# Encoder layer on 8 cores: new order at the beginning, for the root row and at the end, and six weight units cast from float32 twice

## The edit

- Beginning: `VA` is requested directly behind `KA`, and the table constants behind it; two of the four bias pieces wait until the third unit has landed; the token rows of block 2 and the remaining tables move some steps back.
- Root row: for block 3 alone (`J_XT`) the read-back `RB` moves from step 7 to step 9, the two last token chunks from steps 3 and 6 to steps 6 and 7, and the multiplications `M` from steps 9, 11, 13, 15 to steps 14, 15, 15, 16.
- End: the gates of the last block are computed ahead of the products, with their tanh results in eight places of `XT` that are free by then; the first three output tiles begin on six of the eight chunks of `mT`; the last two norms have their own columns for sums, and three of the last stores go out from SyncE's queue and no longer from GpSimd's.
- Weights: `H4` to `H7`, `OUT0` and `OUT1` are cast from float32 at their first and their second use (blocks 0 and 1) and stored as bfloat16 behind the second.

```diff
 NW = 4
...
     if J_XT <= j <= n_tb:
-        for si, item in ((1, ("SQ", j, 2)), (2, ("XQ", j, 3)), (4, ("SQ", j, 3)), (4, ("RS", j)), (5, ("RW", j)), (7, ("RB", j))):
+        late = j == J_XT
+        for si, item in ((1, ("SQ", j, 2)), (2, ("XQ", j, 3)), (4, ("SQ", j, 3)), (4, ("RS", j)), (5, ("RW", j)), (9 if late else 7, ("RB", j))):
             out.setdefault(si, []).append(item)
         for c in range(4):
-            out.setdefault((0, 2, 3, 6)[c], []).append(("XT", j, c))
-            out.setdefault(9 + 2 * c, []).append(("M", j, c))
+            out.setdefault((0, 2, 6, 7)[c] if late else (0, 2, 3, 6)[c], []).append(("XT", j, c))
+            out.setdefault((14, 15, 15, 16)[c] if late else 9 + 2 * c, []).append(("M", j, c))
     j = k + 3
...
-    order += [("tables", 2), ("tables", 5)] + four("X", 2)
+    order += [("tables", 2), ("tables", 5)]
     lagging = []
     turns = []
...
+                o = 3 if k == 0 else 0
                 norms.setdefault(o + 1 + 3 * t, []).append(("NS", k + 2, t))
                 norms.setdefault(o + 2 + 3 * t, []).append(("NC", k + 2, t))
         if k == 0:
-            norms.setdefault(0, []).append(("bias", 2))
-            norms.setdefault(1, []).append(("bias", 3))
+            for i in range(4):
+                norms.setdefault(1 + i // 2, []).append(("X", 2, i))
+            norms.setdefault(2, []).append(("bias", 2))
+            norms.setdefault(3, []).append(("bias", 3))
             for i, piece in enumerate((6, 9, 7, 10, 8, 11)):
-                norms.setdefault(1 + i, []).append(("tables", piece))
+                norms.setdefault(3 + i, []).append(("tables", piece))
         total = sum(weight(f) for f in fills)
         done = 0.0
         n_na = 16
...
-            if f[0] == "T" and si < (14 if k == 0 else 12):
+            if f[0] == "T" and si < (15 if k == 0 else 12):
...
-        value_step()
-        order.append(last.pop(0))
-    order += [w[1] for w in turns] + last + out_items(n_tb - 1)
+    gates = [it for it in last if it[0] == "G"]
+    products = [it for it in last if it[0] == "P"]
+    value_step()
+    order += gates[0:2]
+    value_step()
+    order += gates[2:6] + [w[1] for w in turns] + gates[6:7]
+    for n, it in enumerate(products):
+        order += [it] + gates[7 + n:8 + n]
+    order += out_items(n_tb - 1)
     out = []
...
-    first = [nm not in [u[0] for u in units[:j]] for j, (nm, k) in enumerate(units)]
-    n_early = first.index(False)
-    assert sum(first) == len(UNITS)
+    use = [[u[0] for u in units[:j]].count(nm) for j, (nm, k) in enumerate(units)]
+    kept = [u == (nm in SECOND) for (nm, k), u in zip(units, use)]
+    cast = [u <= (nm in SECOND) for (nm, k), u in zip(units, use)]
+    n_early = cast.index(False)
+    assert sum(kept) == len(UNITS)
...
+    def y_sums(i):
+
+        return SM_END + 4 * (i % 2) if i >= n_own - 2 else SM_Y + 4 * (i % 2)
+
+    def th_place(i):
+
+        item = C.th_item[i]
+        if item[0] == "G" and item[1] == n_tb - 1:
+            return 2 + (2 * item[2] + item[3]) % 8
+        return i % 2
+
+    def th_tile(i):
+        n = th_place(i)
+        return th[:, n, :] if n < 2 else XT_f[:, (n - 2) * 512:(n - 1) * 512]
+
     def th_taken(i):
-        item = C.th_item[i]
+
+        same = [j for j in range(i) if th_place(j) == th_place(i)]
+        if not same:
+            return None
+        item = C.th_item[same[-1]]
         if item[0] == "Z":
             return s_sz, C.sz[item]
...
             j = C.unit[unit_of(item)]
-            if first[j]:
-                e.wait_ge(d_wc[units[j][0]], 16)
+            if cast[j]:
+                e.wait_ge(d_wc[units[j][0]], 16 * (use[j] + 1))
             else:
-                e.wait_ge(d_wb[j % NW], 16 * sum(not first[i] for i in range(j % NW, j + 1, NW)))
+                e.wait_ge(d_wb[j % NW], 16 * sum(not cast[i] for i in range(j % NW, j + 1, NW)))
             return weights(j % NW, units[j][0])
...
+
+        def outputs(item, a, b):
+            _, k, t, half = item
+            w = unit_of_work(item)
+            bank = bank_of(item) if a == 0 else MM[C.fill[item] % NMM]
+            for kc in range(a, b):
+                m = e.matmul(bank[:, :], lhsT=mT[:, kc, t * 128:(t + 1) * 128], rhs=w[:, kc, :], start=(kc == 0),
+                             stop=(kc == 7))
+            if b == 8:
+                m.then_inc(s_fill, 1)
...
-                t = item[2]
-                w = unit_of_work(item)
-                bank = bank_of(item)
-                for kc in range(8):
-                    if t == 0 and item[3] == 0 and kc >= 5:
-                        e.wait_ge(s_mT, 8 * k + kc + 1)
-                    m = e.matmul(bank[:, :], lhsT=mT[:, kc, t * 128:(t + 1) * 128], rhs=w[:, kc, :], start=(kc == 0),
-                                 stop=(kc == 7))
-                m.then_inc(s_fill, 1)
+                n = 2 * item[2] + item[3]
+                if k < n_tb - 1:
+                    if n == 0:
+                        e.wait_ge(s_mT, 8 * (k + 1))
+                    outputs(item, 0, 8)
+                elif n == 0:
+                    begun = [("Y", k, 0, 0), ("Y", k, 0, 1), ("Y", k, 1, 0)]
+                    e.wait_ge(s_mT, 8 * k + 6)
+                    for it in begun:
+                        outputs(it, 0, 6)
+                    e.wait_ge(s_mT, 8 * k + 8)
+                    for it in begun:
+                        outputs(it, 6, 8)
+                elif n >= 3:
+                    outputs(item, 0, 8)
             elif what == "turn":
                 turn(item)
...
-                if i >= 2:
-                    e.wait_ge(*th_taken(i - 2))
-                e.activation(out=th[:, i % 2, :], in_=bank[:, :], func=AF.Tanh, scale=0.5).then_inc(s_th, 1)
+                taken = th_taken(i)
+                if taken:
+                    e.wait_ge(*taken)
+                if th_place(i) >= 2:
+                    e.wait_ge(s_hT, C.hT["H", n_tb, 7])
+                e.activation(out=th_tile(i), in_=bank[:, :], func=AF.Tanh, scale=0.5).then_inc(s_th, 1)
             elif what == "Y":
                 t, half = item[2], item[3]
                 i = 4 * k + t
-                sy = SM_Y + 4 * (t % 2)
+                sy = y_sums(i)
                 bank = filled(item)
                 if i >= 2:
...
-                if first[j - NW]:
+                if kept[j - NW]:
...
+        after = {C.unit_end[units[j - NW]] - 1: j for j in range(NW, len(units)) if cast[j]}
         e.memset(small[:, SM_MH:SM_MH + 1], -0.5).then_inc(s_memset, 1)
...
+                    load_direct(1)
+                    e.wait_ge(d_wc[units[1][0]], 16)
                     e.dma_start(out=cbh[:, 0:N_CB], in_=cst[:, N_CA:N_CA + N_CB]).then_inc(d_cb, 16)
-                    load_direct(1)
                 if k == 1 and t == 3:
                     load_direct(2)
...
         for xi in range(NXR):
-            e.wait_ge(d_y[xi], 16 * len(range(xi, n_own - 1, NXR)))
+            e.wait_ge(d_y[xi], 16 * len(range(xi, n_own - 4, NXR)))
     def sp_prog(e):
         def store_unit(j):
             nm = units[j][0]
-            e.wait_ge(d_wc[nm], 16)
+            e.wait_ge(d_wc[nm], 16 * (use[j] + 1))
...
         def load_unit(j):
             nm, k = units[j]
-            if not first[j]:
+            if not cast[j]:
                 e.wait_ge(s_fill, C.unit_end[units[j - NW]])
-                if first[j - NW]:
+                if kept[j - NW]:
                     e.wait_ge(d_cv[units[j - NW][0]], 16)
-                if k <= 2:
+                if k <= 3:
                     e.wait_ge(d_cv[nm], 16)
                 e.dma_start(out=wbuf[:, j % NW, 0:8 * U_W[nm]], in_=w_bf[nm]).then_inc(d_wb[j % NW], 16)
-            if j > 0 and first[j - 1]:
+            if j > 0 and kept[j - 1]:
                 store_unit(j - 1)
...
+            if n == 2:
+                e.wait_ge(d_wc[units[2][0]], 16)
             e.dma_start(out=rp[i], in_=rpbx[:, i, :]).then_inc(d_rp[n], 16)
-        e.wait_ge(d_wc[units[2][0]], 16)
         for j in range(n_early + 3):
...
+        for i in range(n_own - 4, n_own - 1):
+            e.wait_ge(s_xo, i + 1)
+            e.dma_start(out=y[i * 128:(i + 1) * 128, :], in_=xr[:, i % NXR, :]).then_inc(d_ye, 16)
         e.wait_ge(s_xo, n_own)
         e.dma_start(out=y[(n_own - 1) * 128:, 0:512], in_=xr[:, (n_own - 1) % NXR, 0:512]).then_inc(d_yl[0], 16)
         e.wait_ge(d_yl[0], 16)
+        e.wait_ge(d_ye, 16 * 3)
```

More of the change, by code:

```diff
@@ L18 @@
 NW = 4
+SECOND = ["H%d" % f for f in range(4, 8)] + ["OUT0", "OUT1"]
 NPT = 3
@@ L158, in work_order @@
             for t in range(4):
-                o = 2 if k == 0 else 0
+                o = 3 if k == 0 else 0
                 norms.setdefault(o + 1 + 3 * t, []).append(("NS", k + 2, t))
@@ L204, in work_order @@
     last = h_items(n_tb - 1)
-    for i in range(LAG):
-        value_step()
-        order.append(last.pop(0))
-    order += [w[1] for w in turns] + last + out_items(n_tb - 1)
```

(19 more changed lines are left out.)

## What the kernel has to compute

```python
def encoder_layer(x, c, w_ada, b_ada, g_pre, g_post, w_in, na_rpb, sw_sink, w_pa, w_pb, w_out):
    ada = jnp.einsum('bd,de->be', jax.nn.silu(c), w_ada) + b_ada
    shift, scale, gate = jnp.split(ada[:, None, :], 3, axis=-1)
    h = rms_norm(x, g_pre) * (1 + scale) + shift
    proj = jnp.einsum('bsd,de->bse', h, w_in)
    qa, ka, va, za, qb, kb, vb, zb, ga, gb = jnp.split(proj, cuts, axis=-1)
    oa = neighbourhood_attention(qa, ka, va, na_rpb) * jax.nn.silu(za)     # 8 heads, 8 x 16 tokens around each
    ob = sliding_window_attention(qb, kb, vb, sw_sink) * jax.nn.silu(zb)   # |t-s| <= 128, ALiBi, sink
    merged = (jax.nn.sigmoid(ga) * jnp.einsum('bse,ed->bsd', oa, w_pa)
              + jax.nn.sigmoid(gb) * jnp.einsum('bse,ed->bsd', ob, w_pb))
    y = jnp.einsum('bsd,de->bse', merged, w_out)
    return x + gate * rms_norm(y, g_post)
```

## The kernel as it stood

| | before |
|---|---|
| time, median of 3 runs | 2554.34 us |
| profiled execution, own time | 2575.91 us |
| its span, slowest core | 2574.3 us |
| spans of the 8 cores | 2545.7 to 2574.3 us |
| granted TensorE clock, cores 0 to 3 / 4 to 7 | 0.993 to 0.995 / 0.979 to 0.983 |
| busy: PE, DVE, ACT, POOL | 2505.6, 1527.3, 1273.0, 420.8 us |
| DMA moved | 511.75 MB |

### Profiler output for the unedited kernel

One profiled execution on the slowest core, in us unless ns is written; L12 is line 12 of the kernel. 1 busy time (PEld: TensorE's weight loads), 2 busy tenths in 40 slices (PEclk: granted clock), 3 DMA queues, 4 the chain that ended last, 5 costly groups with the idle time before them and its releaser, 6 DMA issues.

```text
span 2574.3 us, 57240 instructions; the slowest of 8 cores (2545.7 to 2574.3 us)
## 1 busy us (share of the span) xinstructions
PE 2505.6 (97%) x18512; PEld 1313.0 (51%) x18512; DVE 1527.3 (59%) x2874; ACT 1273.0 (49%) x2108; POOL 420.8 (16%) x565
## 2 busy tenths in 40 slices
PE   4999999999999999999999999999999999999998
PEld 1453554644555545555544556445546455555443
DVE  1655555667555566665556667555557575555773
ACT  3553545555454545454545454545555554544442
POOL 1002120211111111212121212120212111111122
PEclk8999999999999999999999999999999999999999
DMA  9989865655565565656474747566556566664444
GB/s 254 235 248 237 245 213 178 197 194 195 192 214 188 191 204 181 213 177 217 173 234 149 239 161 230 180 208 201 194 191 197 189 197 199 198 205 157 161 167 147
DMA packets 106892, 511.75 MB, mean 199 GB/s; under 512 B 14352, under 2 KB 14576, under 8 KB 84080
## 3 DMA queue, kind: packets, MB, share of 16 engines
q1 hardware_dynamic: 53328, 322.29, 37.2%
q0 software_dynamic: 25488, 98.99, 12.7%
q10 hardware_dynamic: 27792, 86.82, 12.2%
HBM read 466.44 MB, written 57.22 MB: 203 GB/s over the span
## 4 chain that ended last, share of the span: by engine, by line
PE 92%; DMA 3%; ACT 1%; issue 1%; DVE 1%; POOL 0%; SPq 0%; ACTq 0%; DVEq 0%; POOLq 0%
PE MM L596 30%; PE MM L601 13%; PE MM L762 11%; PE MM L772 10%; PE MM L586 7%; PE MM L576 6%; PE S L645 4%; PE OB L682 3%; PE S L652 3%; PE OB L693 2%; PE MM L745 1%; PE MM L622 1%; DMA wbuf<-w_ada 1%; ACT hT L852 1%; DMA wbuf<-w_VA 1%
## 5 line engine op out<-in xcount | busy, mean ns | idle before, releaser
L596 PE MATMUL MM<-hT,wbuf 128*128 128x512 bf16 x3584 | 865.5, 386 | 5.3 <-ACT hT L852 4.5
L932 ACT ACTIVATE PT<-S 128x1024 bf16<-128x1024 f32 (+1 forms) x560 | 538.5, 962 | 245.3 <-PE S L645 138.7
L910 ACT ACTIVATE th<-MM 128x512 f32<-128x512 f32 x480 | 286.9, 598 | 578.5 <-PE MM L596 366.0
L596 PEld LDWEIGHTS MM<-hT,wbuf 128*128 128x128 bf16 x3584 | 324.3, 99 | 386.3 <-issue 94.7
L601 PE MATMUL MM<-hT,wbuf 128*128 128x256 bf16 x3072 | 374.4, 276 | 2.7 <-ACT hT L852 1.5
L1288 POOL TENSOR_TENSOR mT<-m 128x512 bf16<-128x512 f32 x160 | 211.1, 1319 | 818.5 <-DVE m L1158 818.5
L976 DVE TENSOR_TENSOR PT<-PT,TS 128x1024 bf16<-128x1024 bf16 x230 | 160.4, 697 | 299.6 <-ACT PT L932 299.5
L601 PEld LDWEIGHTS MM<-hT,wbuf 128*128 128x128 bf16 x3072 | 290.4, 99 | 58.0 <-issue 21.5
L762 PE MATMUL MM<-oT,wbuf 128*128 128x512 bf16 x1280 | 317.3, 384 | 1.0 <-DVE oT L1200 1.0
L772 PE MATMUL MM<-wbuf,mT 128*128 128x512 bf16 x1280 | 302.3, 380 | 0.8 <-POOL mT L1288 0.8
L1158 DVE SCALAR_TENSOR_TENSOR m<-th,MM 128x512 f32<-128x512 f32 x320 | 211.5, 684 | 100.0 <-PE MM L762 99.4
(11 more groups left out here) (134 smaller groups left out, 2296.5 us busy)
## 6 DMA issues: line engine op xcount, KB each, us to landing
wbuf<-bf_H SPq DMA_DIRECT2D x152, 768.0 KB, 5.8
xr<-xe POOLq DMA_DIRECT2D x80, 512.0 KB, 4.8
y<-xr POOLq DMA_DIRECT2D x79, 512.0 KB, 4.4
wbuf<-bf_OUT SPq DMA_DIRECT2D x38, 1024.0 KB, 6.2
XQ<-xe ACTq DMA_DIRECT2D x73, 512.0 KB, 4.3
XT<-xt ACTq DMA_DIRECT2D x72, 512.0 KB, 7.9
wbuf<-bf_QA SPq DMA_DIRECT2D x19, 1024.0 KB, 6.3
wbuf<-bf_KA SPq DMA_DIRECT2D x19, 1024.0 KB, 6.0
```

The costliest lines, as they stand in the source:

```text
L596: m = e.matmul(bank[:, :], lhsT=w[:, kc, c0:c0 + 128], rhs=hT[:, kc, o:o + 512], start=(kc == 0), stop=(kc == 7))
L910: e.activation(out=th[:, i % 2, :], in_=bank[:, :], func=AF.Tanh, scale=0.5).then_inc(s_th, 1)
L932: e.activation(out=pt, in_=sc, func=AF.Exp).then_inc(s_exp, 1)
```

## Forecast, written ahead of the run

The prediction took TensorE, busy for 97% of the span, to bound the kernel, so only its waits could change. Beginning, root row and end came off: 2554 - 4 - 5.5 - 4 = about 2541 us, range 2530 to 2555.

## On the chip

Run time went up by 1.0%.

| | before | after |
|---|---|---|
| time of the undisturbed runs | 2552.55, 2554.34 us | 2579.41, 2580.37, 2580.45 us |
| ratio, 95% interval | 1 | 1.0104 (1.0075 to 1.0134) |
| profiled execution, own time | 2575.91 us | 2579.41 us |
| spans of cores 0 to 3 | 2545.7, 2554.5, 2545.9, 2550.8 us | 2570.1, 2575.6, 2572.7, 2577.3 us |
| granted TensorE clock, cores 0 to 3 | 0.993 to 0.995 | 0.991 to 0.992 |

A forecast was written before the change was run, and what follows sets the result against it.

The forecast's parts named there:

- Pulling the gate units forward: End of the kernel: gates computed early fill most of the 2.2 us that TensorE is idle from 2500 to 2520 us.
- the second casts: Blocks 1 and 2: six stores move and six float32 units are read again; with four slots of lead each, counted as nothing.
- the term for the end: End of the kernel: early output tiles, gates pulled forward, separate stores and sums together save about 4 us.
- The early output tiles: Before the first output product: three output tiles begin on the chunks that are ready, saving 2 us of TensorE waits.
- The own sums and stores: End of the kernel: the separate stores and sums give perhaps another 0.5 us.
- The beginning: Start of the kernel: w_VA, requested directly behind w_KA, lands some 3 to 6 us earlier; 4 us counted.
- The root row: Block 1: multiplications needing the reciprocal roots move from step 9 to step 14, so TensorE's stall goes; 5.5 us.
- Feared most: Block 2: second casts land late, each of six by up to 15.16 us, giving about 2632 us; slower by over 2%: 0.01.

## Looking back

### Why the prediction was wrong

The prediction said 2541 us (2530 to 2555); measured were 2580 us, 1.0% slower. Within 2% was right, the direction and the range were not.

**The main cause** is a wait that the new order of the end made. The weights pass through four slots, and each unit serves two gates and two products. With the gates seven ahead of the products (three and a half units), the first gate of `H4` comes right behind the last product of `H0`, in whose slot `H4` must land. So each of `H4` to `H7` was requested only when TensorE already stood for it: 18.3 us of waits on core 0, in landings of 4.2 to 4.4 us. The second output half was requested four products early, too late for its landing of 7.8 us, and cost 2.3 us more. From the last exponential to the end the kernel took 98.9 us in place of 74.2 us. With the old order put back it took 2554.9 us, 0.9990 of before. With the gates six ahead the four waits fell to 9.1 us (ratio to before 1.0056), and with three ahead they were gone (2555.3 us).

This table takes the time from the last exponential on apart (mean of cores 0 to 3, us, rounded):

| kernel | matmuls run | TensorE idle | behind the last matmul | sum |
|---|---|---|---|---|
| before | 61.1 | 3.5 | 9.6 | 74.2 |
| after | 70.0 | 22.5 | 6.4 | 98.9 |
| after, old order at the end | 60.8 | 2.7 | 6.3 | 69.8 |
| after, gates six ahead | 62.6 | 11.2 | 6.3 | 80.2 |
| after, gates three ahead | 60.3 | 2.2 | 6.3 | 68.8 |

**The step that failed**: "Pulling the gate units forward fills most of the 2.2 us that TensorE is idle". It priced the gap that the gates fill and never asked what they hold. All it needed stood in the code: four slots, two gates and two products for each unit, gates seven ahead. `H0` to `H3` then fill the four slots when `H4` is wanted. The prediction itself counted "four slots of lead" for each unit at the second casts, but not here, where the gates use them up. The step was counted as a gain of some 1.5 us and cost 19.0 us of idle time and about 9 us of slower matmuls.

**The rest of the term for the end** came out near its sum by luck. About 4 us were counted, and with the gates three ahead the tail was 74.2 - 68.8 = 5.4 us shorter, but not by those parts. The early output tiles were to give 2 us; the wait before the first output product was only 0.8 us on core 0, and it went. The gates were to fill most of 2.2 us of waits; before there were 1.1 and 1.0 us on core 0, and with three ahead one of 1.7 us is left; with seven ahead none was left, at the price above. The own sums and stores were to give 0.5 us and gave 3.3 us, from 9.6 to 6.3 us behind the last matmul. The chain of core 0 shows where, before and then with the gates three ahead (start, us, what):

```profile
2538.17 1.74 issue
...
2539.93 0.63 POOL y L1309
...
2540.60 0.32 POOL small L1299
```

```profile
2538.03 0.41 POOL small L1349
```

L1309 issues a store of the output, and L1299 (L1349 in the kernel after) is the first step of the root of the last norm. Before, GpSimd issued the store first, at 2539.93 us, though TensorE had ended at 2536.1 us. With the separate sums and the store on SyncE's queue the root begins 1.1 us behind the last matmul and not 4.5 us. Which of the two does it was not tried alone.

**A second part of the same loss** is the clock. TensorE was granted 1.00 before and 0.82 after from 2500 to 2520 us on core 0, a mean of its two levels, 2.4 and 1.2 GHz. Behind stands of 4.5 to 4.7 us the first eight matmuls took 3.20 to 3.57 us and not 1.73 us, and behind two of the four the next four took 1.6 to 1.7 us and not 0.86 us. In all, the matmuls from the last exponential on took 70.0 us in place of 61.1 us, some 9 us more. The Trainium skill, "TensorE: Matmul & The Clock Gate", section "HAM oscillation — how this bites in real kernels", describes a loop in which every wait for a DMA makes the next group of matmuls start at the low clock. The kernel after agrees, and when the waits were gone the stretch was back at 1.00. With the gates six ahead it was not every wait: on cores 0 to 3 the stands were 1.7 to 2.6 us, and behind 13 of the 16 the matmuls kept the high clock (1.89 us for the first eight).

**The beginning** was to give 4 us, since `VA` was asked for earlier. The mechanism was right: TensorE's wait for `VA`, 5.5 to 8.1 us on the eight cores before, is gone, and the first exponential came at 80.3 and not 84.8 us. But by step 16 the gain was gone (132.7 against 133.0 us). In core 3's chain the token rows of block 2, requested after the attention had begun, took 34.5 us to land (start, us, what):

```profile
87.59 34.52 DMA xr<-xe
```

The DMA engines were at least 95% busy from 80 to 160 us on core 4. That the late rows are what took the gain back was read from the chain and not tried by a run.

**The root row** was to give 5.5 us. With it changed alone the kernel took 2555.6 us against 2555.5 us. Its stall did go (9.4 us on core 3), and a wait for float32 weights of 10.0 us took its place. In the chain of core 3 the store of a unit to DRAM, 17.6 us with the DMA engines 99% busy, comes before the request of the next unit. With no `H` unit stored in block 1, and the gates three ahead, those waits fell from 5.4 to 7.6 us down to 0 to 2.3 us on cores 0 to 3; but then the root row of the next block made TensorE wait 8.5 to 14.2 us, and the ratio to before was 1.0033. The prediction took the one wait it saw for the only one; both transfers went through the same full DMA engines.

**The second casts** were counted as nothing, and that held: with the six units cast once the ratio was 1.0104 as well. Feared most was the opposite, up to 91 us in block 2; TensorE waited 0 to 3.2 us for a float32 unit there (340 to 460 us) on the eight cores.

**Not settled**: with the gates three ahead the tail was 4.8 to 6.7 us shorter on cores 0 to 3, yet the time was 0.9991 of before (0.9967 to 1.0014). A gain of 5.4 us is 0.2% and lies within that interval, so the times neither show nor exclude it. In its profiled execution those cores came to the last exponential 2.8 us later than before, with the four cores up to 11.4 us apart, and the slowest core sets the time. Open too is what evens out the beginning: on the mean of cores 0 to 3 the kernels stood 11.7 us apart at step 40 (225.3 to 237.0 us), and at step 84 none was ahead of before by more than 0.7 us (431.1 against 431.8 us).

### What to carry to other kernels

Before work is pulled ahead, count the buffers that its early half holds until its late half runs: the lead, in buffers, plus the one to come must fit, and the time from the last use of a slot to the next use must exceed the landing time (here some 4.3 us of landing against 0, 2.6 or about 10 us of TensorE work). Where the DMA engines are full, as here in the first 260 us, taking away the wait that is seen may only show the one behind it, so price such a term by when the bytes are all in and not by the length of the stall. And where several cores run one program, look at milestones core by core: they told in one view that all of the loss lay at the end. Last, compare the parts of a sum where they can be measured: here a sum of 4 us came near the measured 5.4 us while each part of it was off.

### What the runs showed of the hardware

- Landing times followed the load and not the bytes. A bfloat16 H unit of 768 KB landed 4.2 to 4.4 us after its request at the end on core 0, where little else was under way (the DMA engines were 35% busy from 2500 to 2520 us, the pauses between units counted in). 512 KB of token rows took 34.5 us, and a write of one root value for each token of a block 23.0 us, where the engines were 97 to 100% busy. The Trainium skill, "DMA: Bandwidth & Descriptors", section "Anatomy of one DMA — SWDGE (gpsimd) path", gives about 2.0 us plus the bytes over 436 GB/s for transfers that GpSimd issues; this one came from SyncE's queue. For 768 KB that is 3.8 us, an estimate from that page. The quiet end of the trace agrees within 0.4 to 0.6 us, and the loaded beginning is far from it.
- Four stands of some 4.7 us and one of about 2.2 us (means of cores 0 to 3) cost some 9 us more than themselves, through matmuls at the low clock. With the gates six ahead the stands were 1.7 to 2.6 us, and 13 of 16 cost nothing of the kind.
- Adding one product and one gate (2.6 us of TensorE) between request and use took 2.6 us off each wait on the mean of cores 0 to 3.
- In the chain of before, GpSimd issued a store ahead of the last norm's root, which began 4.5 us behind the last matmul. With the store on SyncE's queue and separate sums it began 1.1 us behind it, and the time behind the last matmul fell from 9.6 to 6.3 us.
